# Interleaving the last gate, the fourth branch product and the transposes of the merged branches in a two-layer mixer block

## The diff under test

TensorE's order after the attention products of the four heads (`mo`) becomes: the third branch's product; the transposes of the attention output; row blocks 0 and 1 of g7; the first column half of the fourth branch's product; row blocks 2 to 5 of g7; the transposes of the first half of `merged`; row blocks 6 and 7 of g7; the second column half of the fourth branch's product; row blocks 0 to 2 of the first `w_out` product; the transposes of the second half of `merged`; the rest. The stream of weights is laid out in this order: three slots hold g7's eight row blocks and the fourth branch's four. The scaling of the attention output moves from VectorE to ScalarE, whose list and VectorE's follow the new order. No matmul is added or removed. The diff is whole:

```diff
--- before.py
+++ after.py
@@ -486,13 +486,13 @@
                     release(SPLIT_SLOTS[held[i]], name)
                 return chunk, done
 
-            def split_gemm(name, hi, lo, tiles, nk, width=512, source=None, base=0, pairs=None, between=None):
+            def split_gemm(name, hi, lo, tiles, nk, width=512, source=None, base=0, pairs=None, between=None, at_k=4):
 
 
                 w, done = source or split_chunks(width)
                 outs = [open_bank((name, t)) for t in tiles]
                 for k in range(nk):
-                    if between and k == 4:
+                    if between and k == at_k:
                         between()
                     if pairs and k % 2 == 0:
                         moved(pe, (pairs, k // 2))
@@ -1165,14 +1165,34 @@
                     mm(o[:, 0:64], mpT[:, h, 0:P], mv[:, 0, h * 64:(h + 1) * 64])
                     mm(o[:, 64:128], mpT[:, h, P:T], mv[:, 0, h * 64:(h + 1) * 64], True, False)
                     mm(o[:, 64:128], mpT[:, h, T:384], mv[:, 1, h * 64:(h + 1) * 64], False, True, sem)
-                split_gemm((f"g{L}", 7), xT_hi, xT_lo, [0, 1], KD)
+                branch_product(2)
                 for h in range(4):
                     moved(pe, (f"mo{L}", h))
                 mixer_features(3, y3)
-                branch_product(2)
-                branch_product(3)
-                to_features(f"mgT{L}", lambda t, k: merged[:, t, k * P:(k + 1) * P], f"mg{L}")
-                split_gemm((f"wo{L}", 0), yT_hi, yT_lo, [0, 1], KD, pairs=f"mgT{L}")
+
+                def last_branch(cb, at):
+                    split_gemm((f"br{L}3", cb), yT_hi[:, 6:8, :], yT_lo[:, 6:8, :], [0, 1], 2, 512, source, at)
+
+                def merged_features(half):
+                    to_features(f"mgT{L}", lambda t, k: merged[:, t, k * P:(k + 1) * P], f"mg{L}", None,
+                                (2 * half, 2 * half + 1))
+
+                source = split_chunks()
+                gate_outs = [open_bank(((f"g{L}", 7), t)) for t in range(2)]
+
+                def last_gate(ks, at):
+                    for i, k in enumerate(ks):
+                        for t, (o, sem) in enumerate(gate_outs):
+                            split_products(o, sem, xT_hi, xT_lo, t, k, *source[0](at + i), k == 0, k == KD - 1)
+                last_gate((0, 1), 0)
+                moved(pe, (f"yT{L}", 3))
+                last_branch(0, 2)
+                last_gate((2, 3, 4, 5), 4)
+                merged_features(0)
+                last_gate((6, 7), 8)
+                last_branch(1, 10)
+                source[1](((f"br{L}3", 1), 1))
+                split_gemm((f"wo{L}", 0), yT_hi, yT_lo, [0, 1], KD, pairs=f"mgT{L}", between=lambda: merged_features(1), at_k=3)
                 tile_gemm((f"wo{L}", 1), yT_hi, yT_lo)
                 pe.wait_ge(S(f"pT_lo{L}"), 1)
                 source = split_chunks()
@@ -1708,12 +1728,21 @@
                 gate(6)
                 for h in range(4):
                     evacuate((f"mpT{L}", h), mpT[:, h, :], lambda ps: ps[:, 0:384])
+                head(at + 27)
+                for h in range(4):
+                    act.wait_ge(S(f"minv{L}"), h + 1)
+                    ps, free = take(act, (f"mo{L}", h))
+                    for t in range(2):
+                        ins = A(y3[:, t, h * 64:(h + 1) * 64], ps[:, t * 64:t * 64 + 64], ACT.Copy, scale=minv[:, h, t:t + 1])
+                    ins.then_inc(free, 1)
+                evacuate_hi("yT", 3)
                 head(at + 29)
+                evacuate_hi("mgT", 0)
+                evacuate_hi("mgT", 1)
                 gate(7)
-                evacuate_hi("yT", 3)
                 head(at + 31)
-                for q in range(4):
-                    evacuate_hi("mgT", q)
+                evacuate_hi("mgT", 2)
+                evacuate_hi("mgT", 3)
                 head(at + 35)
                 norm_root(L, 2, 0)
                 features_hi(L, 2, 0)
@@ -2422,25 +2451,21 @@
                     V_.tensor_reduce(mmx[:, h, 1:2], s[:, P:384], AX, ALU.max, negate=True)\
                         .then_inc(S(f"mmx{L}"), 1)
                 part(at + 26)
-                part(at + 27)
+                for h in range(4):
+                    dve.wait_ge(S(f"mP{L}"), h + 1)
+                    V_.reciprocal(minv[:, h, :], msum[:, h, :]).then_inc(S(f"minv{L}"), 1)
                 gated_branch(1, 0)
                 gated_branch(1, 1)
-                for h in range(4):
-                    dve.wait_ge(S(f"mP{L}"), h + 1)
-                    link(V_.reciprocal(minv[:, h, :], msum[:, h, :]))
-                    ps, free = take(dve, (f"mo{L}", h))
-                    for t in range(2):
-                        ins = V_.tensor_scalar(y3[:, t, h * 64:(h + 1) * 64], ps[:, t * 64:t * 64 + 64],
-                                               minv[:, h, t:t + 1], None, ALU.mult)
-                    ins.then_inc(free, 1)
+                part(at + 27)
+                gated_branch(2, 0)
+                feature_lo("yT", 3)
+                part(at + 28)
+                gated_branch(2, 1)
+                gated_branch(3, 0)
                 part(at + 29)
-                feature_lo("yT", 3)
-                gated_branch(2, 0)
-                gated_branch(2, 1)
-                part(at + 30)
-                gated_branch(3, 0)
                 feature_lo("mgT", 0)
                 feature_lo("mgT", 1)
+                part(at + 30)
                 gated_branch(3, 1)
                 part(at + 31)
                 feature_lo("mgT", 2)
@@ -2582,7 +2607,8 @@
         branch = [column_blocks(x["w_branch_2"][L, n]) for n in range(4)]
         pieces += [up_blocks(x["ffn1_up_2"][L]), down[0],
                    column_blocks(w[:, :2048]), w[:, 2048:2208],
-                   gate[:40], branch[0], gate[40:56], branch[1], gate[56:], branch[2], branch[3],
+                   gate[:40], branch[0], gate[40:56], branch[1], branch[2],
+                   gate[56:58] + branch[3][:2] + gate[58:] + branch[3][2:],
                    column_blocks(x["w_out_2"][L]), column_blocks(x["w_ple_2"][L]), column_blocks(x["w_ple_gate_2"][L]),
                    up_blocks(x["ffn2_up_2"][L]), down[1]]
     pieces.append(column_blocks(mod[:, 2 * D:]))
```

## What the kernel has to compute

```python
def token_mix(x, w_in, ...):
    (sgu_u, sgu_v, ret_q, ret_k, ret_v, ret_g, pool_in,
     c_q, c_kv, k_rope, gate_logits) = _split(x @ w_in, IN_SIZES)
    ys = (sgu_mixer(...), retention_mixer(...), pool_mixer(...), mla_mixer(...))
    gates = jax.nn.sigmoid(gate_logits).reshape(bsz, seq, N_BRANCH, dm)
    merged = gates[:, :, 0] * (ys[0] @ w_branch[0])
    for n in range(1, N_BRANCH):
        merged = merged + gates[:, :, n] * (ys[n] @ w_branch[n])
    return merged @ w_out
```

## Where the time went without the edit

| | |
|---|---|
| time, median of 3 (range) | 1789.26 us (1786.34 to 1792.15) |
| the profiled execution's own time | 1787.02 us |
| its span | 1785.2 us |
| TensorE matmul busy | 1697.8 us, 95% of the span |
| VectorE busy | 1090.6 us, 61% |
| ScalarE busy | 828.6 us, 46% |
| mean granted TensorE clock | 0.968 of full speed |
| chain that ended last | TensorE 84%, VectorE 9%, ScalarE 3%, DMA 2% |

### Its profile

How to read it: one execution, slowest core, us unless ns; L and a number is a source line. 1 busy time by engine, 2 the same in 40 slices (tenths; PEclk the granted TensorE clock), 3 DMA queues, 4 the chain that set the end, 5 groups by cost and what they waited for, 6 DMA issues and landing times.

```text
span 1785.2 us, 24091 instructions
## 1 busy us (share of the span) xinstructions
PE 1697.8 (95%) x9832; PEld 1373.6 (77%) x9832; DVE 1090.6 (61%) x1618; ACT 828.6 (46%) x1208; POOL 62.3 (3%) x48
## 2 busy tenths in 40 slices
PE   7999988779999999999989999999999999899998
PEld 2878877677468887887878888788887878788886
DVE  3579576977245546555776555655556557775555
ACT  3444565535034444553635444444435546354442
POOL 0000133110000000000000000000000000000000
PEclk9999998888999999999989999999999999999999
DMA  8333421010465555543435555565555434365553
GB/s 346 142 121 116 165 72 26 26 49 1 165 243 180 181 189 185 199 156 120 163 141 212 189 182 186 204 206 186 187 191 190 169 136 155 130 224 185 182 186 118
DMA packets 41517, 285.75 MB, mean 160 GB/s; under 512 B 4416, under 2 KB 6592, under 8 KB 8000
## 3 DMA queue, kind: packets, MB, share of 16 engines
q1 hardware_dynamic: 39120, 268.61, 42.8%
q0 software_dynamic: 2288, 15.60, 2.2%
HBM read 283.14 MB, written 1.05 MB: 159 GB/s over the span
## 4 chain that ended last, share of the span: by engine, by line
PE 84%; DVE 9%; ACT 3%; DMA 2%; issue 1%; SPq 0%; POOL 0%; DVEq 0%; ACTq 0%; POOLq 0%
PE psum L415 80%; PE psum L418 3%; DVE arena L1757 2%; DMA ring<-stream 2%; DVE ring_lo L1763 2%; DVE cst L1757 1%; DVE arena L1760 1%; DVE cst L1763 1%; ACT cst L1321 1%; DMA arena<-stream 1%; DVE cst L1988 1%; ACT arena L1321 0%; ACT w_hi L1321 0%; ACT L1587 0%; DVE arena L2222 0%
## 5 line engine op out<-in xcount | busy, mean ns | idle before, releaser
L1763 DVE TENSOR_TENSOR ring_lo<-ring,w_hi 128x1024 fp32r<-128x1024 f32 x416 | 489.0, 1221 | 241.6 <-ACT w_hi L1321 240.3
L1321 ACT ACTIVATE w_hi<-ring 128x1024 fp32r<-128x1024 f32 x416 | 415.6, 1053 | 322.2 <-DMA ring<-stream 250.5
L415 PE MATMUL psum<-w_hi,xT_hi 128*128 128x512 f32 (+1 forms) x1184 | 466.1, 394 | 12.9 <-DVE xT_lo L1763 12.2
L415 PE MATMUL psum<-w_hi,xT_lo 128*128 128x512 f32 (+1 forms) x1184 | 461.0, 389 | 0.0
L415 PE MATMUL psum<-ring_lo,xT_hi 128*128 128x512 f32 (+1 forms) x1184 | 460.5, 389 | 0.0
L415 PEld LDWEIGHTS psum<-w_hi,xT_hi 128*128 128x128 f32 x1184 | 224.5, 190 | 59.4 <-issue 14.8
L415 PEld LDWEIGHTS psum<-w_hi,xT_lo 128*128 128x128 f32 x1184 | 224.3, 189 | 46.6
L415 PEld LDWEIGHTS psum<-ring_lo,xT_hi 128*128 128x128 f32 x1184 | 224.7, 190 | 44.0
L1757 DVE TENSOR_TENSOR arena<-psum,arena 128x256 f32<-128x256 f32 (+1 forms) x144 | 73.8, 519 | 175.8 <-ACT arena L1598 124.6
L1321 ACT ACTIVATE arena<-psum 128x512 f32<-128x512 f32 (+6 forms) x165 | 87.0, 556 | 194.9 <-PE psum L415 139.5
L415 PE MATMUL psum<-arena 32*32 32x32 f32 (+7 forms) x2088 | 143.4, 257 | 33.9 <-ACT arena L1542 7.0
(11 more groups left out here) (245 smaller groups left out, 1828.6 us busy)
## 6 DMA issues: line engine op xcount, KB each, us to landing
ring<-stream SPq DMA_DIRECT2D x249, 1024.0 KB, 4.8
arena<-ln_params POOLq DMA_DIRECT2D x6, 1024.0 KB, 6.2
arena<-par POOLq DMA_DIRECT2D x2, 1858.0 KB, 9.6
arena<-stream SPq DMA_DIRECT2D x3, 1024.0 KB, 7.0
arena<-x_in POOLq DMA_DIRECT2D x2, 1024.0 KB, 8.9
ring<-rpb_bands SPq DMA_DIRECT2D x4, 512.0 KB, 6.1
cst<-const POOLq DMA_DIRECT2D x1, 1728.0 KB, 7.9
arena<-ctx_in POOLq DMA_DIRECT2D x1, 1024.0 KB, 19.1
```

Of the source, the lines that this page charges most:

```text
L415: owe(nc.tensor.matmul(o, lhsT, rhs, start=first, stop=last), sem)
L1321: return A(o, i, ACT.Copy)
L1763: return V_.tensor_tensor(o, a, b, ALU.subtract)
```

## Expected

TensorE, ending last in the stretch, was taken as the bound. Each layer saves 8.8 - 1.2 = 7.6 us, two about 15, taken as 14: 1789.3 - 14 = 1775.3 us; predicted 1775, range 1769 to 1784.

## Timing with the edit

Faster: a run takes 1.2% less time than it did.

| | before | after |
|---|---|---|
| time, median (range) | 1790.7 us (1786.34 to 1801.78, 4 runs) | 1768.24 us (1767.55 to 1774.21, 4 runs) |
| ratio, 95% interval | | 0.9884 (0.9845 to 0.9924) |
| span of the profiled execution | 1785.2 us | 1766.5 us |
| mean granted TensorE clock | 0.968 | 0.976 |

A forecast was written before the change was run, and what follows sets the result against it.

The forecast's parts named there:

- The two waits, 6.2 and 6.4 us, should nearly go: Merged transposes, layers one and two: TensorE's waits for VectorE's fourth-branch additions should vanish, except about 1 us before the second pair.
- the remainder: Before the second merged transposes: a wait of about 1 us expected to stay; 1.2 us of loss left per layer.
- The lower clock costs 2.6 us in each layer: Behind the longer transpose wait: nine slowed matmuls cost about 1.8 us more and the transposes about 0.8, in each layer.
- I take 14, since some may be lost to waits for weights: Whole kernel: the two layers' saving of about 15 us was cut to 14 for possible waits for weights.
- The sum by rows, 15: Both layers: 7.6 us saved in each, about 15 us in all, before the cut to 14.
- Taking the scaling off VectorE: Attention output: eight small operations leave VectorE and should fall into ScalarE's idle time; no saving was assigned.
- The way to the other side: Each layer: ScalarE holds up weight roundings, TensorE stands three or four times over 3 us; about 1796 us, slower chance 0.04.

## Afterwards

### Why the prediction was right in its mechanism and too small in its size

The prediction was 1775 us, 14 us less than before, in a range of 1769 to 1784. Measured were 1768.24 us, 0.8 us under the range; the ratio, 0.9884 (0.9845 to 0.9924), is that of a gain of 14 to 28 us in 1789.

**The main cause.** TensorE, the engine that ends last here, stood still twice in each layer until VectorE had added the fourth branch into `merged`, and ran at the lower clock behind the second stop. The change puts four row blocks of the last gate ahead of the first merged transposes and three feature blocks of `w_out` ahead of the second, and both waits are gone. From the attention products to the next transposes of tokens a layer took 60.90 and 59.94 us before and takes 52.06 us in both layers after: 16.72 us. With matmuls without use laid into the waits, which kept the clock up and left the transposes waiting as long, the old kernel took 58.24 and 58.23 us there. So 4.37 of the 16.72 us are the lower clock and the other 12.35 are, nearly all, the standing still.

**What the second stop was made of.** In the old order VectorE did not go straight on to the second half's additions (four operations, 2.8 us). It first idled 1.45 us for ScalarE's copy of the first merged transposes and then spent 1.31 us on their lo part. The prediction speaks of the additions alone. Putting them first in the old order was not tried.

**"The two waits, 6.2 and 6.4 us, should nearly go": right, and the remainder was over-sized.** The prediction left 1.2 us of loss in each layer; the trace shows one stop of 0.27 in each. Its reckoning was that VectorE has 2.4 us of weight parting and 2.8 us of additions behind the fourth product, against 4.2 us of matmuls, so that 1 us is missing. But the parting began at 895.18, while the fourth product still ran (its last matmul starts at 895.90), and the additions were ready at 900.19, 0.57 us before they were needed. The sigmoid of the last gate, which the rounding stands behind, could start at 892.92, since the gate ends ahead of the fourth product's second half.

**A stop costs more than its bracket.** The idle time in the record counts from the modelled end of the instruction before. For a matmul that is 0.39 us behind its start, but in a stream the next one starts 0.23 us behind it; eight transposes have a record of 1.03 us or more, but the next instruction starts 0.79 us behind them where nothing is waited for. Counted by starts, the first stop is 899.63 - 897.17 - 0.23 = 2.23 us, and the second 5.41 - 0.79 = 4.62 in the first layer and 5.39 - 0.79 = 4.60 in the second. That is 6.8 us in each layer where 6.2 and 6.4 are written, which the prediction left out. Less the one new stop, 0.65 - 0.23 = 0.42 us by starts, it is 6.4 us; beyond the clock, 6.18 and 6.17 were measured. The Trainium skill, "TensorE: Matmul & The Clock Gate", section "Step-by-step: what each phase is for", says that the drain of one matmul overlaps the fill of the next, so that a single matmul costs more than one of a stream. The rows here are in line with it, 0.39 against 0.23 us, though 0.39 is reckoned from a modelled end.

**"The lower clock costs 2.6 us in each layer": right in the first, too much in the second.** It measured 2.66 and 1.71 us. The second group of transposes took 1.97 us in both layers; behind it the spacing of nine matmuls was stretched in the first layer, and of five in the second. The prediction had read the first layer alone and doubled it. The Trainium skill, "TensorE: Matmul & The Clock Gate", section "Wait — 56ns, not 53.3ns?", gives 426.7 ns from start to start for 512 columns at 1.2 GHz and 215.7 at 2.4 GHz. The rows here have 0.43 us, which agrees, and 0.23, which is some 5% more; the granted clock was 0.57 in the mean from 900 to 912 us.

**"I take 14, since some may be lost to waits for weights": this deduction failed.** One stop of 0.27 us in each layer, for the lo part of `w_out`'s weights, is all that the bracketed rows of the stretch show. The sum by rows, 15, was nearer to the 16.72 that the stretch gained.

**"Taking the scaling off VectorE": no part of the gain.** The prediction had given it no term, and that was right. With VectorE scaling again in the changed order the stretch is 52.06 us in both layers, and with ScalarE scaling in the old order it is 60.92 and 59.95. VectorE had idle time to hold it: in the changed kernel it idles 1.71 us ahead of the attention's lo part.

**Which parts of the order are needed.** Taking `w_out`'s blocks away from ahead of the second transposes gives back 11.46 us; leaving the last gate in one piece gives back 6.85. With the `w_out` part alone in the old order 10.27 of the 16.72 us come. So this one line carries the larger share. The last gate in one piece, with the third branch's product moved ahead and the `w_out` part kept, gained 9.87 us, no more than the `w_out` part alone: the rest comes only with the fourth product parted round the gate. Whether that parting needs the third product ahead was not tested.

**What stays open.** The medians differ by 22 us, the two stretches by 16.72, which would be a ratio of 0.9907, inside the interval. In the two profiled executions 1.99 us of the 18.7 lie ahead of the first stretch, where nothing was changed; between the stretches and behind them the difference is 0.1 us each. Those places vary by themselves: the attention products start at 870.25 us in the changed kernel and at 873.29 with the scaling back on VectorE, while TensorE's list is the same, and between the stretches the eight kernels have from 572.0 to 577.1 us. The single times of the kernel before ran from 1779.91 us at a mean granted clock of 0.973 to 1802.2 at 0.958. The changed kernel's ran at 0.970 to 0.976, so part of its lead may be a clock that fell less often elsewhere. But the new order with VectorE scaling came out at the same ratio, 0.9885, in six more runs, so chance is not shown either. I read 16.7 us as the change's effect in the stretch; the other 5 us or so are open.

**The way to the other side**, ScalarE holding up the rounding of weights so that TensorE stands for over 3 us several times, did not occur. It was not empty: with the last gate in one piece a wait of that kind came, 3.03 us in each layer, with the rounding of `w_out`'s weights held behind ScalarE's copies of the merged transposes.

### What to carry to other kernels

Where the engine that ends last waits for a short chain on another one, look for its own work that needs nothing of the chain and lay it ahead of the wait; a product whose first inputs are ready can be begun before its last ones are, as `w_out` here. Compare the chain's length with that of the work laid ahead (here 5.2 against 4.2 us, less what overlaps what ran before), and count a wait by starts, not by its bracket, with the slow matmuls behind it: in the first layer 6.2 us of brackets were worth 8.84. Look also at what the waited-for engine does ahead of the awaited work: 2.8 us of the second stop were VectorE waiting for and handling another result. When single times vary by more than the gain, measure between two marks outside the change: here that stretch took 52.06 us in both layers with either engine scaling, while single times of these kernels ran from 1762.64 to 1774.61 us.

### What the runs showed of the hardware

Equal waits do not bring equal clocks. Behind the same stop of 3.03 us at the same place of the program, the kernel with the last gate in one piece kept the full clock in the first layer and fell to the lower level in the second, 1.35 us of difference in the stretch (the granted clock around it was 1.00 and 0.83). The eight transposes right behind the wait of 2.07 us took 1.27 us in the first layer of the kernel before, 1.77 in the one where ScalarE scales, and 1.09 in the second layer of both. Behind the waits of 3.97 to 4.30 us they took 1.97 every time.
